# A hybrid encoder's fused stage: its large projection products set singly between groups of small products

## The chip, the core and the metric

The kernel runs on one core of one Trainium2 chip. The metric is device microseconds (us) of that core, from the start of the program to its end; lower is better. Three executions of the kernel before took 2320.78, 2325.97 and 2330.53 us, the median being 2325.97 us. TensorE is called PE in the profile, its weight loads PEld, VectorE DVE, ScalarE ACT, GpSimd POOL and SyncE SP.

## What is computed

The reference is one layer of a bidirectional encoder, run over a prompt of 1024 tokens and a sample of 512 with the same weights. The normed input `h` goes through one wide projection; its columns feed two recurrent mixers, an RWKV-7 one (8 heads of 64) and an HGRN2 one (4 heads of 128). Their outputs go through an output projection, then a mixture of 32 experts, and a last norm. Cut to what matters here:

```python
u = jnp.einsum('btd,dc->btc', h, w_in[i])            # all projections, 1024 -> D_IN
y_a = _rwkv7_mixer(...)                              # first columns of u
y_b = _hgrn2_mixer(u, ...)                           # last columns of u: q, two gates f, input i, gate g

def step(S, inp):                                    # inside _rwkv7_mixer, token by token, both directions
    r_t, w_t, k_t, v_t, kk_t, b_t = inp
    sa = jnp.einsum('dbhvk,dbhk->dbhv', S, -kk_t)
    S = S * w_t[..., None, :] + sa[..., None] * b_t[..., None, :] + v_t[..., None] * k_t[..., None, :]
    y_t = jnp.einsum('dbhvk,dbhk->dbhv', S, r_t)
    return S, y_t
```

The kernel doesn't go token by token: it takes 32 tokens as a chunk, in which the recurrence becomes a triangular system that is solved with small matrix products.

## The kernel before

The program has stages that run one after the other: the norm and the projections of the RWKV columns, then the stage that the change is in (`mix_rwkv_project_hgrn`), then the HGRN2 scan with the output projection, the routing, and the experts with the final norm.

**The fused stage** does two things at once. One is the RWKV recurrence over 48 chunks (`CHUNKS`), which is a chain: a chunk's state is needed by the next. The other is the HGRN projections, which nothing in the stage's recurrence needs: 18 columns of 128 channels (`COLS`) by three spans of 512 tokens are 54 units, and each unit is 8 products of 128x128 weights with 128x512 inputs, summed in one PSUM bank (`h_pp`, two of them). Their job is to fill PE while the chain waits for DVE and ACT.

**The order on PE is written out by hand.** The loop over `steps()` has 50 steps, `c` from -2 to 47. In a step three chunks are in work: `a = c + 2` gets its score products (`scores`, L1221) and the first two powers of the triangular inverse (`power` 0 and 1, lines L1229 and L1231, in `ps_a`); `b = c + 1` gets powers 2, 3 and 4 (L1231 and L1234, in `ps_b`); `c` gets the back end: `right` (L1246 and L1250) makes the right-hand side, `solve` (L1259 and L1262) applies the inverse and starts the output, `grow` (L1271 and L1275) updates the state and ends the output. Each of these is a group of 16 or 32 small products on 32x32, 64x32 or 64x64 pieces of the array. Between groups `project(it, lo, hi)` (L1202) issues the large products number `lo` to `hi` of the step.

**How many large products a step has** is set by `sent`: 16 are issued ahead (`BEGUN`), steps 0 to 15 have nine (`RATE`, `FULL` is 16), and the steps from 16 on have eight. In those, run 0 is empty, as `max(run - 1, 0)` says:

```python
def sent(step, run):
    return BEGUN + (RATE * step + run if step < FULL else
                    RATE * FULL + (RATE - 1) * (step - FULL) + max(run - 1, 0))
```

So `project(it, 0, 3)` is three products in the first steps and two later on. 32 steps with eight products have all three chunks (`c` from 14 to 45), and 14 steps with nine (`c` from 0 to 13). In six units of each of these two parts a projected block is also transposed on PE (`turned`, L1210, four passes each).

**What PE waits for.** `right` waits for the state and the output copy of the chunk before (DVE L1539, ACT L1405, `m_oacc`); `solve` for ACT's copy of the right-hand side (L1370, `m_rs`) and the finished inverse; `grow` for ACT's four copies of the solution (L1379, `m_v`); power 0 for DVE's transpose of the masked scores (L1544); each later power for DVE's copy and transpose of the power before (L1441, L1443). DVE and ACT take their work in an order written out in the same way. ACT empties a finished unit (`unit`) in the place that `done_in` gives by the run in which its last product falls. `logs` and `exps` (L1351 to L1360) turn the gates, with an ACT table load ahead of them, and stand ahead of the output copy `m_oacc` on ACT in the steps that have them.

Of the kernel before, what the change touches and what calls it, by code (L numbers as in the profile page):

```python
# [120 lines left out]
class Kernel:  # L121
# [799 lines left out]
    def mix_rwkv_project_hgrn(self, spent):  # L921
# [17 lines left out]
        with ExitStack() as ctx:  # L939
# [89 lines left out]
# [4 lines that stand above are left out]
# [5 lines left out]
            def done_in(step, lo, hi):  # L1038

                out = []  # L1040
                for n in range(UNITS):
                    k, s = divmod(n, SPANS)
                    for at, turned in ((KT * n + KT - 1, False), (KT * n + KT + 3, True)):
                        if sent(step, lo) <= at < sent(step, hi) and (not turned or COLS[k][1] == 1):
                            out.append((at, k, s, turned))
                return [o[1:] for o in sorted(out)]
# [11 lines left out]
            with nc.Block() as block:  # L1058
# [127 lines left out]
                def _(eng):  # L1186
# [4 lines left out]
                    def project(it, lo, hi):  # L1191

                        for p in range(sent(it, lo), sent(it, hi)):
                            n, c = divmod(p, KT)
                            k, s = divmod(n, SPANS)
                            if n >= UNITS:
                                return
                            if c == 0:
                                ko, so = divmod(n - 2, SPANS)
                                self.waits(eng, (w_loaded[k % 3], (k // 3 + 1) * 16) if s == 0 else None,  # L1200
                                           act_h.at("unit", place(ko, so, COLS[ko][1] == 1)) if n >= 2 else None)
                            last = nc.tensor.matmul(pp[n % 2][:], wcol[(k + 2) % 3][:, c], self.hT[:, c, span(s)], start=c == 0,  # L1202
                                                    stop=c == KT - 1)
                            if c == KT - 1:
                                last.then_inc(*pe_h.inc("unit"))
                            ki, si = divmod(n - 1, SPANS)
                            if c == 3 and COLS[ki][1] == 1:
                                self.waits(eng, act_h.at("unit", place(ki, si)))
                                for i in range(SPAN // P):
                                    last = nc.tensor.transpose(pp[1 - n % 2][:, i * P:(i + 1) * P],  # L1210
                                                               iraw[si][:, i * P:(i + 1) * P], self.ident[:])
                                last.then_inc(*pe_h.inc("unit"))
# [12 lines left out]
                    def power(ps, u, i):  # L1225
                        for j in range(PAIRS):
                            for q in quad:
                                if i == 0:
                                    last = nc.tensor.matmul(ps[q, j, 0:CH], pw[u][q, j], m0[q, j], start=True, stop=True)  # L1229
                                elif i < 4:  # L1230
                                    last = nc.tensor.matmul(ps[q, j, 0:2 * CH], pw[u][q, j], px[u][q, j], start=True,  # L1231
                                                            stop=True)
                                else:
                                    last = nc.tensor.matmul(ps[q, j, CH:2 * CH], pw[u][q, j], px[u][q, j, CH:],  # L1234
                                                            start=True, stop=True)
                        return last
# [42 lines left out]
                    for c, has_a, has_b, has_c in steps():  # L1279
                        it, a, b = c + 2, c + 2, c + 1  # L1280
                        if has_c:
                            right(c)
                        project(it, 0, 3)
                        if has_b:
                            self.waits(eng, dve_a.at("turn2", b))
                            power(ps_b, b % 2, 2).then_inc(*pe_b.inc("I2"))
                        if has_c:
                            solve(c)
                        if has_a:
                            scores(a)  # L1290
                        project(it, 3, 4)
                        if has_c:
                            grow(c)
                        if has_b:
                            self.waits(eng, dve_b.at("turn3", b))
                            power(ps_b, b % 2, 3).then_inc(*pe_b.inc("I3"))
                        project(it, 4, 6)
                        if has_a:
                            self.waits(eng, dve_a.at("P0", a))
                            power(ps_a, a % 2, 0).then_inc(*pe_a.inc("I0"))  # L1300
                        project(it, 6, 9)
                        if has_b:
                            self.waits(eng, dve_b.at("turn4", b))
                            power(ps_b, b % 2, 4).then_inc(*pe_b.inc("I4"))
                        if has_a:
                            self.waits(eng, dve_a.at("turn1", a))
                            power(ps_a, a % 2, 1).then_inc(*pe_a.inc("I1"))

                @block.scalar
                def _(eng):  # L1310
# [55 lines left out]
                    for c, has_a, has_b, has_c in steps():  # L1366
                        it, a = c + 2, c + 2
                        if has_c:
                            self.waits(eng, pe_c.at("R", c))
                            nc.scalar.activation(rs[:].rearrange("p (i w) v -> p w i v", w=2), ps_ru, ACT.Copy  # L1370
                                                 ).then_inc(*act_c.inc("r"))
                        for k, s, turned in done_in(it, 0, 3):
                            unit(k, s, turned)
                        if has_c:
                            self.waits(eng, pe_c.at("UO", c))
                            for q in range(P // CH):
                                d = q % 2
                                out = vz[c % 2][quad[q], d * PAIRS:(d + 1) * PAIRS].rearrange("p (i w) v -> p w i v", w=2)
                                last = nc.scalar.activation(out, ps_ru[quad[q]], ACT.Copy)  # L1379
                            last.then_inc(*act_c.inc("u"))  # L1380
                        if has_a:
                            self.waits(eng, pe_s.at("S", a))
                            rows(a, 1)
                            self.waits(eng, dve_a.at("mask0", a))
                            rows(a, 0)
                            self.waits(eng, dve_a.at("mask1", a))
                            for q in range(P // CH):
                                d = q % 2
                                last = nc.scalar.activation(m0[quad[q]], sm[a % RING][quad[q], d * PAIRS:(d + 1) * PAIRS, 0:CH],
                                                            ACT.Copy)  # L1390
                            last.then_inc(*act_a.inc("m0"))
                        for k, s, turned in done_in(it, 3, 4):
                            unit(k, s, turned)
                        for m in range(2 * PAIRS):
                            if it == whole(m) + 1:
                                logs(m)
                            if it == whole(m) + 3:
                                exps(m, 0)
                                exps(m, 1)
                            if it == whole(m) + 4:  # L1400
                                exps(m, 2)
                                decays(m)
                        if has_c:
                            self.waits(eng, dve_c.at("grown", c), (out_stored, 16 * 4 * (c // 4 - 1)) if c >= 8 else None)
                            nc.scalar.activation(oacc[c // 4 % 2][:, c % 4], ps_x[:, :, M * RH:M * RH + 2 * RH], ACT.Copy  # L1405
                                                 ).then_inc(*act_c.inc("O"))
                        for k, s, turned in done_in(it, 4, RATE):
                            unit(k, s, turned)
# [1744 lines left out]
```

## Time and profile before

| | |
|---|---|
| median of three executions | 2325.97 us |
| the profiled execution | 2317.24 us |
| its span, first to last instruction | 2315.7 us |
| PE busy over the span | 2215.1 us (96%), 28004 passes |
| DVE, ACT, POOL busy | 45%, 31%, 18% |
| the 832 passes of L1202 | 414.0 us busy |
| mean granted TensorE clock | 0.984 of full speed |

An f32 product is shown as two passes, so a group of 16 products reads x32, and one large product reads x2. The profile is one execution, and takes a pass's end from a model: a busy PE isn't a PE at its peak. That is why the sums below go from the start of one group to the start of the next, and not by busy time. "issue" as the reason of an idle time means that the engine waited for nothing that the profile shows.

### The profile page before, as it was taken

Reading aid. Unit: us, or ns where it says so; the run is one execution under the profiler, and the core shown is the slowest. Engines: PE = TensorE matmul, PEld = TensorE weight load, DVE = VectorE, ACT = ScalarE, POOL = GpSimd, SP = SyncE. Lnnn points to the kernel's source line nnn. Section 1 sums busy time; section 2 is a strip of 40 time slices with the busy share of each in tenths; the row PEclk is TensorE's granted clock in tenths of the full one; section 3 lists DMA queues with packets and bytes.
Section 4 is the critical chain, followed back from the end, with each engine's and each line's share of the span. In section 5 each row is a group of like instructions: output and inputs, shape, how many; then the busy total and the mean of one; then the engine's idle time right before and its main releaser. Section 6 shows DMA issues by size and latency. Waiting matters only on the chain. (4 is left out here: it accounts for less than half of the span.)

```text
span 2315.7 us, 64509 instructions
## 1 busy us (share of the span) xinstructions
PE 2215.1 (96%) x28004; PEld 1453.8 (63%) x28004; DVE 1032.3 (45%) x2221; ACT 717.5 (31%) x1446; POOL 407.9 (18%) x506
## 2 busy tenths in 40 slices
PE   7999999999999999999997999998999999999996
PEld 4444445445555555555556766756888888888884
DVE  3336767833654654644656765655211111111114
ACT  4224545623454543543642322222000000000003
POOL 1012222310000000000002120013524333233231
PEclk9999999999999999999998999998999999999998
DMA  4103444443333333333338754262999999999997
GB/s 144 37 23 128 153 147 137 167 113 93 94 105 88 91 103 94 94 104 89 84 107 258 233 169 132 97 236 70 363 381 335 357 364 328 354 357 335 353 335 293
DMA packets 359966, 436.66 MB, mean 189 GB/s; under 512 B 164994, under 2 KB 296198, under 8 KB 351536
## 3 DMA queue, kind: packets, MB, share of 16 engines
q1 hardware_dynamic: 343232, 397.94, 50.5%
q0 software_dynamic: 14384, 35.19, 6.0%
q8 instruction: 192, 3.15, 0.6%
q10 hardware_dynamic: 2112, 0.01, 0.1%
q14 instruction: 46, 0.38, 0.1%
HBM read 329.84 MB, written 104.50 MB: 188 GB/s over the span
## 5 line engine op out<-in xcount | busy, mean ns | idle before, releaser
L1202 PE MATMUL h_pp<-hT,r_wcol 128*128 128x512 f32 x832 | 414.0, 620 | 3.3 <-ACT h_iraw L1317 3.3
L2925 PEld LDWEIGHTS e_ps_gu<-e_xT,e_wu 128*128 128x128 f32 x2048 | 233.6, 192 | 14.3 <-issue 14.3
L2925 PE MATMUL e_ps_gu<-e_xT,e_wg 128*128 128x128 f32 x2048 | 235.2, 276 | 0.0
L2925 PE MATMUL e_ps_gu<-e_xT,e_wu 128*128 128x128 f32 x2048 | 233.8, 275 | 0.0
L2925 PEld LDWEIGHTS e_ps_gu<-e_xT,e_wg 128*128 128x128 f32 x2048 | 232.5, 193 | 0.4 <-DVE e_xT L3043 0.4
L2934 PE MATMUL e_ps_y<-e_wd,e_hid 128*128 128x512 f32 x512 | 225.1, 592 | 0.8 <-DVE e_hid L3097 0.8
L1202 PEld LDWEIGHTS h_pp<-hT,r_wcol 128*128 128x128 f32 x832 | 141.8, 190 | 124.6 <-issue 109.4
L522 PE MATMUL h_pp<-hT,r_wcol 128*128 128x512 f32 x480 | 209.1, 593 | 1.3 <-DVE hT L794 1.3
L3050 DVE TENSOR_SCALAR e_y<-e_ps_y,e_row 128x512 f32<-128x512 f32 x31 | 23.3, 750 | 325.0 <-PE e_ps_y L2934 325.0
L2934 PEld LDWEIGHTS e_ps_y<-e_wd,e_hid 128*128 128x128 f32 x512 | 94.8, 190 | 108.8 <-issue 107.1
L522 PEld LDWEIGHTS h_pp<-hT,r_wcol 128*128 128x128 f32 x480 | 90.3, 191 | 109.7 <-issue 108.1
L2989 ACT ACTIVATE e_silu<-e_ps_gu 128x512 f32<-128x512 f32 x31 | 18.5, 597 | 410.3 <-PE e_ps_gu L2925 396.6
L2718 POOL DMA_INDIRECT e_x<-h,e_idx x128 | 124.6, 973 | 55.6 <-issue 29.5
L2286 PE MATMUL o_ps_out<-o_wout,y 128*128 128x512 f32 x288 | 129.4, 594 | 4.0 <-DVE y L2520 4.0
L2041 POOL MEMSET g_mask<- 128x256 f32 x1 | 0.3, 312 | 735.3 <-POOLq L1058 735.3
L1379 ACT ACTIVATE m_v<-m_ps_x 32x256 f32<-32x256 f32 x192 | 71.9, 374 | 147.0 <-PE m_ps_x L1262 145.3
L3057 DVE TENSOR_TENSOR e_hid<-e_ps_gu,e_silu 128x512 f32<-128x512 f32 x31 | 21.4, 691 | 204.7 <-PE e_ps_gu L2925 204.7
L776 POOL TENSOR_TENSOR r_spans<-r_spans 128x512 f32<-128x512 f32 x24 | 42.0, 1768 | 370.6 <-DVE r_spans L866 370.6
L522 PE MATMUL r_pp<-hT,r_wcol 128*128 128x512 f32 x240 | 105.4, 592 | 0.0
L2286 PEld LDWEIGHTS o_ps_out<-o_wout,y 128*128 128x128 f32 x288 | 52.2, 190 | 58.6 <-issue 58.6
L522 PEld LDWEIGHTS r_pp<-hT,r_wcol 128*128 128x128 f32 x240 | 45.4, 190 | 56.4 <-issue 56.4
L2985 ACT ACTIVATE e_y<-e_ps_y,e_row 128x512 f32<-128x512 f32 x31 | 21.3, 688 | 184.0 <-PE e_ps_y L2934 184.0
(428 smaller groups left out, 3398.3 us busy)
## 6 DMA issues: line engine op xcount, KB each, us to landing
e_wg<-in_moe_w_gate_dram SPq DMA_DIRECT2D x32, 2048.0 KB
e_wu<-in_moe_w_up_dram SPq DMA_DIRECT2D x32, 2048.0 KB
e_wd<-in_moe_w_down_dram SPq DMA_DIRECT2D x32, 2048.0 KB
r_wcol<-in_w_in_dram SPq DMA_DIRECT2D x35, 512.0 KB, 4.7
ar<-r_ar SPq DMA_DIRECT2D x24, 512.0 KB, 2.7
kb<-r_kb SPq DMA_DIRECT2D x24, 512.0 KB, 2.8
m_ar<-ar SPq DMA_DIRECT2D x48, 256.0 KB, 4.7
m_kb<-kb SPq DMA_DIRECT2D x48, 256.0 KB, 3.5
```

The lines of the kernel that those rows point to most:

```text
L522: last = nc.tensor.matmul(pp[k % SPANS][:], wcol[q][:, c], self.hT[:, c, s * SPAN:(s + 1) * SPAN], start=c == 0, stop=c == KT - 1)
L776: nc.gpsimd.tensor_tensor(gx[d][:], gi[d][:], sg[d][:], ALU.subtract).then_inc(*pool_aux.inc(f"gx{d}"))
L1202: last = nc.tensor.matmul(pp[n % 2][:], wcol[(k + 2) % 3][:, c], self.hT[:, c, span(s)], start=c == 0, stop=c == KT - 1)
L1379: last = nc.scalar.activation(out, ps_ru[quad[q]], ACT.Copy)
L2286: last = nc.tensor.matmul(ps_out[:, h * SPAN:(h + 1) * SPAN], y[:, k, tile(FINISHED[n])], wout[:, k, h * SPAN:(h + 1) * SPAN], start=k == ...
L2718: self.nc.gpsimd.indirect_dma_start(self.e_x[u][:, g], None, self.h2.rearrange("t (q e) -> (t q) e", q=4), bass.IndirectOffsetOnAxis(ap=se ...
L2925: last = nc.tensor.matmul(ps[:, q * P:(q + 1) * P], w[u][:, c, q * P:(q + 1) * P], xT[u][:, c * P:(c + 1) * P], start=c == 0, stop=c == KT ...
L2934: last = nc.tensor.matmul(ps_y[:, n * 512:(n + 1) * 512], hid[u][:, q * P:(q + 1) * P], wd[u][:, q, n * 512:(n + 1) * 512], start=q == 0, ...
L2985: return nc.scalar.activation(y[u][:, 0:512], ps_y[:, 0:512], ACT.Copy, scale=gate[u])
L2989: made = nc.scalar.activation(silu[:], ps_g, ACT.Silu)
L3050: return nc.vector.tensor_scalar(y[u][:, 512:], ps_y[:, 512:], gate[u], None, ALU.mult)
L3057: made = nc.vector.tensor_tensor(hid[u][:], ps_u, silu[:], ALU.mult)
```

## The change

Each of the nine runs of a step gets a place of its own. Before, `project` was called with (0, 3), (3, 4), (4, 6) and (6, 9); now it is called nine times, with one run each, between all groups. The number of products of a step, their order among themselves, and the order of the groups among themselves stay. On ACT the emptying of a unit that ends in run 2 moves behind the four copies of `solve`, since run 2 now comes after `solve`; that concerns two units in the whole stage. DVE, POOL and SP keep their order.

```diff
                         if has_c:
                             right(c)
-                        project(it, 0, 3)
+                        project(it, 0, 1)
                         if has_b:
                             self.waits(eng, dve_a.at("turn2", b))
                             power(ps_b, b % 2, 2).then_inc(*pe_b.inc("I2"))
+                        project(it, 1, 2)
                         if has_c:
                             solve(c)
+                        project(it, 2, 3)
                         if has_a:
                             scores(a)
                         project(it, 3, 4)
                         if has_c:
                             grow(c)
+                        project(it, 4, 5)
                         if has_b:
...
                             power(ps_b, b % 2, 3).then_inc(*pe_b.inc("I3"))
-                        project(it, 4, 6)
+                        project(it, 5, 6)
                         if has_a:
...
                             power(ps_a, a % 2, 0).then_inc(*pe_a.inc("I0"))
-                        project(it, 6, 9)
+                        project(it, 6, 7)
                         if has_b:
...
                             power(ps_b, b % 2, 4).then_inc(*pe_b.inc("I4"))
+                        project(it, 7, 8)
                         if has_a:
...
                             power(ps_a, a % 2, 1).then_inc(*pe_a.inc("I1"))
+                        project(it, 8, 9)
...
-                        for k, s, turned in done_in(it, 0, 3):
+                        for k, s, turned in done_in(it, 0, 2):
                             unit(k, s, turned)
...
                             last.then_inc(*act_c.inc("u"))
+                        for k, s, turned in done_in(it, 2, 3):
+                            unit(k, s, turned)
```

The first place is PE's program in a step with nine products, from `right` (L1246, L1250) by power 2 (L1231), `solve` (L1259, L1262) and `scores` (L1221) to `grow` (L1271, L1275). Before:

```order
L1246 MATMUL m_ps_x<-m_v,m_sm 32x64 x16
L1250 MATMUL m_ps_x<-m_state,m_ar 32x64 x16
L1202 MATMUL h_pp<-hT,r_wcol 128x512 x3
L1231 MATMUL m_ps_b<-m_px,m_pw 32x64 x16
L1259 MATMUL m_ps_x<-m_rs,m_xt 32x64 x16
L1262 MATMUL m_ps_x<-m_state,m_ar 32x64 x16
L1221 MATMUL m_ps_s<-m_ar,m_kb 64x128 x16
L1202 MATMUL h_pp<-hT,r_wcol 128x512
L1271 MATMUL m_ps_x<-m_v,m_kbt 64x64 x16
```

And the same stretch of PE's program in the changed kernel:

```order
L1246 MATMUL m_ps_x<-m_v,m_sm 32x64 x16
L1250 MATMUL m_ps_x<-m_state,m_ar 32x64 x16
L1202 MATMUL h_pp<-hT,r_wcol 128x512
L1231 MATMUL m_ps_b<-m_px,m_pw 32x64 x16
L1202 MATMUL h_pp<-hT,r_wcol 128x512
L1259 MATMUL m_ps_x<-m_rs,m_xt 32x64 x16
L1262 MATMUL m_ps_x<-m_state,m_ar 32x64 x16
L1202 MATMUL h_pp<-hT,r_wcol 128x512
L1221 MATMUL m_ps_s<-m_ar,m_kb 64x128 x16
L1202 MATMUL h_pp<-hT,r_wcol 128x512
L1271 MATMUL m_ps_x<-m_v,m_kbt 64x64 x16
```

The three products behind `right` became one there, one between power 2 and `solve`, and one between `solve` and `scores`.

The second place is the end of any step on PE: power 3 (L1231 in `ps_b`), power 0 (L1229), power 4 (L1234), power 1 (L1231 in `ps_a`), and the next step's `right`. Before:

```order
L1231 MATMUL m_ps_b<-m_px,m_pw 32x64 x16
L1202 MATMUL h_pp<-hT,r_wcol 128x512 x2
L1229 MATMUL m_ps_a<-m_m,m_pw 32x32 x16
L1202 MATMUL h_pp<-hT,r_wcol 128x512 x3
L1234 MATMUL m_ps_b<-m_px,m_pw 32x32 x16
L1231 MATMUL m_ps_a<-m_px,m_pw 32x64 x16
L1246 MATMUL m_ps_x<-m_v,m_sm 32x64 x16
```

In the changed kernel:

```order
L1231 MATMUL m_ps_b<-m_px,m_pw 32x64 x16
L1202 MATMUL h_pp<-hT,r_wcol 128x512
L1229 MATMUL m_ps_a<-m_m,m_pw 32x32 x16
L1202 MATMUL h_pp<-hT,r_wcol 128x512
L1234 MATMUL m_ps_b<-m_px,m_pw 32x32 x16
L1202 MATMUL h_pp<-hT,r_wcol 128x512
L1231 MATMUL m_ps_a<-m_px,m_pw 32x64 x16
L1202 MATMUL h_pp<-hT,r_wcol 128x512
L1246 MATMUL m_ps_x<-m_v,m_sm 32x64 x16
```

Powers 4 and 1 and `right`, which stood in one piece, are now apart, and a product more stands ahead of power 3.

The third place is the beginning of a step with eight products, where run 0 is empty. In the changed kernel:

```order
L1246 MATMUL m_ps_x<-m_v,m_sm 32x64 x16
L1250 MATMUL m_ps_x<-m_state,m_ar 32x64 x16
L1231 MATMUL m_ps_b<-m_px,m_pw 32x64 x16
L1202 MATMUL h_pp<-hT,r_wcol 128x512
L1259 MATMUL m_ps_x<-m_rs,m_xt 32x64 x16
L1262 MATMUL m_ps_x<-m_state,m_ar 32x64 x16
L1202 MATMUL h_pp<-hT,r_wcol 128x512
L1221 MATMUL m_ps_s<-m_ar,m_kb 64x128 x16
```

Here power 2 follows `right` at once, where two products stood between them before, and the two products stand around `solve`.

## Rows read from the trace of the kernel before

**Rows 1.** Two stretches: length, busy (instructions) of PE, PEld, DVE, ACT, POOL; PEclk, DMA, GB/s.

```profile
508.31:721.59 213.28, 211.74 (x5677) 123.57 (x5666) 105.99 (x303) 94.55 (x220) 0.00 (x0) 1.00 0.37 94
721.59:1197.47 475.88, 460.56 (x12830) 269.99 (x12825) 257.03 (x725) 225.78 (x511) 0.00 (x0) 1.00 0.36 93
```

**Rows 2.** Timeline of PE, one eight-product step: start us, busy us, line, tile, passes.

```profile
1066.89 0.65 PE L1246 MATMUL m_ps_x<-m_v,m_sm 32*32 32x64 f32 x32
1067.47 0.45 PE L1250 MATMUL m_ps_x<-m_state,m_ar 64*32 64x64 f32 x32
1067.86 1.98 PE L1202 MATMUL h_pp<-hT,r_wcol 128*128 128x512 f32 x4
1069.77 0.65 PE L1231 MATMUL m_ps_b<-m_px,m_pw 32*32 32x64 f32 x32
1070.24 0.62 PE L1259 MATMUL m_ps_x<-m_rs,m_xt 32*32 32x64 f32 x32
1070.80 0.45 PE L1262 MATMUL m_ps_x<-m_state,m_ar 64*32 64x64 f32 x32
1071.18 1.10 PE L1221 MATMUL m_ps_s<-m_ar,m_kb 64*64 64x128 f32 x32
1072.21 1.13 PE L1202 MATMUL h_pp<-hT,r_wcol 128*128 128x512 f32 x2
1073.27 0.69 PE L1271 MATMUL m_ps_x<-m_v,m_kbt 64*64 64x64 f32 x32
...
1074.50 0.65 PE L1231 MATMUL m_ps_b<-m_px,m_pw 32*32 32x64 f32 x32
1075.08 1.98 PE L1202 MATMUL h_pp<-hT,r_wcol 128*128 128x512 f32 x4
1076.99 0.45 PE L1229 MATMUL m_ps_a<-m_m,m_pw 32*32 32x32 f32 x32
1077.38 2.84 PE L1202 MATMUL h_pp<-hT,r_wcol 128*128 128x512 f32 x6
1080.15 0.45 PE L1234 MATMUL m_ps_b<-m_px,m_pw 32*32 32x32 f32 x32
1080.42 0.65 PE L1231 MATMUL m_ps_a<-m_px,m_pw 32*32 32x64 f32 x31
1080.87 0.24 PE L1246 MATMUL m_ps_x<-m_v,m_sm 32*32 32x64 f32 x2
```

**Rows 3.** Timeline of PE, one nine-product step: where it begins and ends.

```profile
645.44 0.65 PE L1246 MATMUL m_ps_x<-m_v,m_sm 32*32 32x64 f32 x32
...
660.27 0.24 PE L1246 MATMUL m_ps_x<-m_v,m_sm 32*32 32x64 f32 x2
```

**Rows 4.** Waits of PE, 721.59 to 1197.47 us: us in total, times, longest.

```profile
PE m_ps_s L1221 <- issue: 3.6, 6, 1.2
...
PE m_ps_x L1246 <- issue: 1.0, 2, 0.7
PE m_ps_x L1275 <- issue: 0.4, 1, 0.4
```

**Rows 5.** Waits of PE, 508.31 to 721.59 us.

```profile
PE m_ps_x L1246 <- issue: 1.4, 1, 1.4
```

**Rows 6.** Waits of PE, 1197.47 to 1223 us, the last two steps.

```profile
PE m_ps_x L1271 <- ACT m_v L1379: 1.2, 2, 0.7
```

**Rows 7.** PE lines, 721.59 to 1197.47 us: the transposes; passes, busy us, mean ns.

```profile
L1210 PE MATMUL h_pp<-ident,h_iraw 128*128 128x128 f32 x24 | 3.6, 272 | 0.0
```

**Rows 8.** DMA queues, 721.59 to 1197.47 us: packets, MB, share of 16 engines.

```profile
q8 instruction: 101, 1.65, 1.5%
```

**Rows 9.** Timelines of ACT and DVE in the step of Rows 2.

```profile
1068.05 0.38 ACT L1370 ACTIVATE m_rs<-m_ps_x 128x256 f32<-128x256 f32 x1 [1.22 <-PE m_ps_x L1250]
...
1076.89 0.31 DVE L1443 STREAM_TRANSPOSE m_pw<-m_px 128x128 f32<-128x128 f32 x1
```

**Rows 10.** Timeline of ACT ahead of 630.50 us, where the wait of Rows 5 ends.

```profile
630.04 0.36 ACT L1405 ACTIVATE m_oacc<-m_ps_x 128x256 f32<-128x256 f32 x1
```

## The prediction

> **What bounds the kernel now.** I read the busy time by stretch first. In the two long parts of the fused stage, the 14 steps with nine products and the 32 with eight, PE is busy for 211.74 of 213.28 us and 460.56 of 475.88 us, at the full granted clock (1.00) in both; DVE and ACT are busy for half of it [rows 1]. So PE sets the stage's pace: what a step costs is the time in which PE gets through its instructions, and a wait that the change covers is worth only what PE stands still now.
>
> Then I read the timeline of PE over a whole step, from the start of `right` to the next: 1080.87 - 1066.89 = 13.98 us with eight products [rows 2], 660.27 - 645.44 = 14.83 us with nine [rows 3]. No gap is in either. They are clean steps: 32 x 13.98 = 447.4 us, but the eight-product part took 475.88 us [rows 1], 28.5 us more. The 14 nine-product steps took 213.28 us against 14 x 14.83 = 207.6 us, 5.7 us more. The transposes explain 3.6 us in each part at most [rows 7].
>
> The waits of PE come third. In the eight-product part "issue" is the reason of nearly all: seven rows, the largest 3.6 us in 6 times, the smallest 0.4 us, together 14.7 us in 26 times [rows 4]. They count less than PE loses, because each starts behind a pass's modelled end, some 0.2 us after its start. In the nine-product part one such row of weight is left, 1.4 us ahead of `right` [rows 5], and that one isn't like the others: ACT's output copy ran from 630.04 to 630.40 us and `right` began at 630.50 us [rows 10]. `right` waits for that copy, so I count it, and the two waits before L1246 in the other part (1.0 us) [rows 4], as waits for ACT.
>
> That leaves 28.5 - 3.6 - 1.2 = 23.7 us in the eight-product part and 5.7 - 3.6 - 1.5 = 0.6 us in the other (0.1 us added per wait for the modelled tail), 24.3 us in all, in which PE lacks instructions. I take them for late instruction blocks: in that part queue q8 brings 101 packets, 1.65 MB, so 16 KB each [rows 8], and PE works off 12830 passes and 12825 weight loads [rows 1], 254 instructions for a packet. A group of 64 passes with 64 weight loads is half a block.
>
> **What the change costs: visits.** I call a visit one stretch of large products between small groups. One product's visit lasts 1072.21 to 1073.27 = 1.06 us, two products' 1.91 us (1067.86 to 1069.77), three products' 2.77 us (1077.38 to 1080.15) [rows 2]. Each further product adds 0.855 us, so each visit costs 0.20 us beyond its products. A nine-product step goes from four visits to nine, an eight-product step from four to eight, as its first run is empty: 1.00 and 0.80 us.
>
> **What it costs: junctions that were smooth.** Where a group is followed by a large product instead of a group of the same tile size, it ends later. Power 2 into `solve` takes 0.47 us (1069.77 to 1070.24), power 3, of the same shape, into a large product 0.58 us (1074.50 to 1075.08): +0.11. Power 4 into power 1 takes 0.27 us, power 0, of the same shape, into a large product 0.39 us: +0.12. Power 1 into `right` takes 0.45 us, against the same 0.58 us: +0.13 [rows 2]. `solve` into `scores` changes the tile size already: its 0.38 us (1070.80 to 1071.18) is what `right`'s like-shaped L1250 takes into a large product (1067.47 to 1067.86, 0.39) [rows 2], so nothing is added, and I take the same for `grow` into power 3. The sum is 0.36 us in each step.
>
> The page TensorEngine Tiling (Array Packing) of the Trainium skill, section Tiling Modes, speaks against this change: a switch of the tiling mode drains the engine. By its count a nine-product step gets eight more switches; the trace agrees, 1.36 us being 0.17 us for each.
>
> **The sum of the costs.** 14 steps x 1.36 = 19.0 us; 32 x 1.16 = 37.1 us; the second step, without a back end, 3 x 0.20 + 0.25 = 0.9 us; the last but one, without a front, 0.6 us; the first and the last none, since their visits stay three. Together +57.6 us, all on PE, which nothing hides.
>
> **What it gives back.** Late instruction blocks: PE now uses up blocks in bursts. From power 4 to the end of `scores`, 256 passes or two blocks, it takes 0.27 + 0.45 + 0.97 + 1.91 + 2.44 = 6.04 us with eight products and 6.90 us with nine [rows 2]. The first sort of step loses 23.7 us in 32 steps, the second 0.6 us in 14: somewhere between, the blocks come in time. After the change the same stretch lasts 0.39 + 1.06 + 0.58 + 1.06 + 0.97 + 0.58 + 1.06 + 0.94 + 1.06 + 1.03 = 8.7 us even with eight products. So I take 23.3 of the 24.3 us as gone; the ends are 0 and 24.3 us. Output copy: `right` comes 0.7 to 0.9 us later after `scores`, so 1.8 of the 2.7 us of waits goes. Solution copy: in the last two steps, without `scores`, `grow` waits 1.2 us [rows 6]; now two products stand there: -1.2 us.
>
> **New waits.** The distance that shrinks most is from `right` to `solve`, with eight products from 2.38 to 0.58 + 1.06 = 1.64 us. ACT's copy ends 1068.43 - 1067.86 = 0.57 us after `right` [rows 2, 9]. From power 3 to power 4 it shrinks from 5.07 to 0.39 + 2 x 1.06 = 2.5 us. Today DVE's transpose for power 4 ends at 1077.20, 2.1 us after power 3 [rows 2, 9], held up by the state's update, which waits for `grow`; as power 3 comes a product later behind `grow`, that falls to 1.1 to 2.1 us. Power 1 to power 2 falls to 1.06 + 0.97 = 2.0 us, with three DVE operations like that transpose (0.31 us) in it [rows 9]. All others keep their distance or gain. I take 0 here; the bounds are 0 and 0.4 us in each step with extra DVE or ACT work, I take some 12 of them, 5 us. Two unit copies on ACT move behind `solve`'s copies, where `grow` has a product's time more than before; that costs nothing. SP and DMAs keep their order.
>
> **Sum:** 57.6 - 23.3 - 1.8 - 1.2 = +31.3 us, +1.3%. Against the profiled execution's 2317.2 us (span 2315.7 and 1.5 around it) that is 2348.5 us; that execution is 8.7 us below the median of the runs shown, 2325.97, so the median to expect is 2357 us.
>
> **Rivals.**
> - The pauses stay. They are no late blocks, or a block's coming doesn't depend on the pace: 57.6 - 3.0 = +54.6 us, 2381 us. For it: that the timeline doesn't show what PE lacks. Against it: the 23.7 us against 0.6 us of the two kinds of step. The page Runtime: NRT & Kernel Launch of the Trainium skill, section Instruction fetch mechanics, holds that going over a block's end is mostly hidden, which leads here; the trace as I read it disagrees, with 24.3 us. Chance 0.14.
> - New waits: DVE's queue decides, if power 4's operand comes later than 2.5 us after power 3 in most steps, say by 0.5 us in 46: 31 + 23 = +54 us, 2380 us. Against it: the 2.1 us above. Chance 0.05.
> - Faster, or even. The mechanism is that a lone product hides its switches: the next group's weight loads and the drain of the group before go on beside it, on PE, in all 203 further visits. With its junctions a visit costs 57.6 / 203 = 0.28 us above; the point from which the change gains is 26.3 / 203 = 0.13 us. At half the price it gives 28.8 - 26.3 = +2.5 us, 2328 us, at a quarter 14.4 - 26.3 = -11.9 us, 2314 us. For it: that today's trace has few lone products between unlike groups. Against it: those that it has pay the same 0.20 us as the visits of two and three [rows 2]. Chances 0.06 and 0.03.
>
> That the order doesn't change as said is excluded: it is written out by hand.
>
> **The numbers.** The forecast has 0.72: +16 to +45 us with the pauses mostly gone. A measurement of this kernel can tell about 0.5%, 12 us. Slower by more than that: 0.72 + 0.14 + 0.05 = 0.91; within it 0.06; faster 0.03. The range starts at 2342 us (+16) and ends at 2383 us, which takes in the case where all pauses stay.
>
> **What would show it.** In the changed profile: one-product visits of 1.06 us, nine or eight to a step; power 2 and power 1 taking 0.58 us, power 4 0.39 us; clean steps of 16.2 and 15.1 us; "issue" waits in the eight-product steps of under 3 us; no wait for DVE or ACT above 0.2 us on power 4, power 2 or `solve`. The forecast is wrong if lone products overlap with the groups (visits under 0.95 us), if the issue waits stay above 10 us, or if PE waits for DVE.

## The result, and the profile after

The changed kernel takes 2356.25 us, the median of 2355.05 to 2358.95 in four executions; the kernel before took 2325.61 us beside it. The ratio is 1.0149, 95% interval 1.0128 to 1.0169: slower by 1.3 to 1.7%, some 35 us. The two medians alone stand 30.6 us apart (1.0132), which lies inside that interval. 2357 us was forecast, 31 us more than before. The profiled executions are 2356.24 and 2317.24 us.

The two long parts of the stage in the profile of the changed kernel; the columns are those of [rows 1]:

```profile
507.21:738.19 230.98, 230.09 (x5654) 119.74 (x5653) 105.74 (x303) 94.92 (x219) 0.00 (x0) 1.00 0.34 86
738.19:1232.60 494.41, 489.57 (x12826) 260.74 (x12825) 259.34 (x725) 228.52 (x511) 0.00 (x0) 1.00 0.35 89
```

PE is busy for 489.57 of 494.41 us in the eight-product steps, a larger share than before, and the stretch is 18.5 us longer. The extra time isn't seen as idling: it lies in the switches, which the busy time counts as work. The nine-product steps grew by 17.7 us. The granted clock is 1.00 in both, as before.

A clean step with eight products in the timeline of PE of the changed kernel answers to [rows 2]:

```profile
1187.17 0.65 PE L1246 MATMUL m_ps_x<-m_v,m_sm 32*32 32x64 f32 x32
...
1188.14 0.65 PE L1231 MATMUL m_ps_b<-m_px,m_pw 32*32 32x64 f32 x32
1188.72 1.12 PE L1202 MATMUL h_pp<-hT,r_wcol 128*128 128x512 f32 x2
1189.77 0.65 PE L1259 MATMUL m_ps_x<-m_rs,m_xt 32*32 32x64 f32 x32
1190.35 0.45 PE L1262 MATMUL m_ps_x<-m_state,m_ar 64*32 64x64 f32 x32
1190.74 1.12 PE L1202 MATMUL h_pp<-hT,r_wcol 128*128 128x512 f32 x2
1191.79 1.10 PE L1221 MATMUL m_ps_s<-m_ar,m_kb 64*64 64x128 f32 x32
...
1199.24 0.45 PE L1234 MATMUL m_ps_b<-m_px,m_pw 32*32 32x32 f32 x32
1199.62 1.13 PE L1202 MATMUL h_pp<-hT,r_wcol 128*128 128x512 f32 x2
1200.68 0.65 PE L1231 MATMUL m_ps_a<-m_px,m_pw 32*32 32x64 f32 x32
1201.26 1.13 PE L1202 MATMUL h_pp<-hT,r_wcol 128*128 128x512 f32 x2
1202.32 0.37 PE L1246 MATMUL m_ps_x<-m_v,m_sm 32*32 32x64 f32 x12
```

The step takes 15.15 us against 13.98. Each lone product's visit is 1.05 to 1.06 us (1188.72 to 1189.77, 1199.62 to 1200.68), power 2 now takes 0.58 us, power 4 0.38, power 1 0.58. No group waits for DVE or ACT here.

The waits of PE in the changed kernel, from 738.19 to 1232.60 us, answer to [rows 4]:

```profile
PE m_ps_x L1262 <- issue: 3.8, 4, 1.4
PE m_ps_s L1221 <- issue: 1.0, 3, 0.5
```

These are all, 4.8 us in 7 times, where there were 14.7 us in 26 times. The waits ahead of `right` [rows 4, 5] and of `grow` in the last two steps [rows 6] are gone; in the nine-product part 0.8 us are left, once, inside `grow`.

Step by step, from the starts of `right` (the third line is the two parts' time less their clean steps; differences are of the times before rounding):

| part of the stage | before | after | difference | forecast |
|---|---|---|---|---|
| 14 clean nine-product steps | 207.6 | 226.8 | +19.2 | +19.0 |
| 32 clean eight-product steps | 447.4 | 484.5 | +37.1 | +37.1 |
| pauses, waits and transposes in both | 34.2 | 14.1 | -20.1 | -25.1 |
| first two steps and last two | 48.4 | 47.5 | -1.0 | +0.3 |
| whole stage | 737.6 | 772.8 | +35.3 | +31.3 |

### The profile page after: what moved, and what is told of

The parts are those of the page before. It is cut to its first block and busy times, and to the rows that moved or that the text cites. A ratio compares the mean times of both kernels' runs of the same rounds, so it can differ in the third digit from the quotient of the medians.

```text
span 2354.7 us, 64509 instructions
## 1 busy us (share of the span) xinstructions
PE 2265.7 (96%) x28004; PEld 1443.0 (61%) x28004; DVE 1033.1 (44%) x2221; ACT 721.3 (31%) x1446; POOL 407.9 (17%) x506
## 5 line engine op out<-in xcount | busy, mean ns | idle before, releaser
L1202 PE MATMUL h_pp<-hT,r_wcol 128*128 128x512 f32 x832 | 465.6, 645 | 3.3 <-ACT h_iraw L1322 3.3
L522 PE MATMUL h_pp<-hT,r_wcol 128*128 128x512 f32 x480 | 209.3, 593 | 1.3 <-DVE hT L794 1.3
L3057 DVE TENSOR_SCALAR e_y<-e_ps_y,e_row 128x512 f32<-128x512 f32 x31 | 23.3, 751 | 324.7 <-PE e_ps_y L2941 313.5
L522 PEld LDWEIGHTS h_pp<-hT,r_wcol 128*128 128x128 f32 x480 | 90.3, 191 | 110.0 <-issue 108.3
L1202 PEld LDWEIGHTS h_pp<-hT,r_wcol 128*128 128x128 f32 x832 | 125.5, 188 | 48.0 <-issue 16.6
L2996 ACT ACTIVATE e_silu<-e_ps_gu 128x512 f32<-128x512 f32 x31 | 18.5, 597 | 410.4 <-PE e_ps_gu L2932 410.4
L1438 DVE TENSOR_TENSOR m_sm<-m_ps_s,m_mask 128x256 f32<-128x256 f32 x96 | 39.5, 423 | 116.9 <-PE m_ps_s L1221 115.5
```

The lines of the kernel that those rows point to most:

```text
L522: last = nc.tensor.matmul(pp[k % SPANS][:], wcol[q][:, c], self.hT[:, c, s * SPAN:(s + 1) * SPAN], start=c == 0, stop=c == KT - 1)
L1438: nc.vector.tensor_tensor(by_dir(sm[a % RING][:, w::2]), by_dir(ps_s[:, w, :, 0:2 * CH]), mask[:].unsqueeze(2).broadcast_to((P, 2, 2, 2 * ...
```

## The experiments

Every kernel was timed beside the kernel before on the same chip. "Block pauses" below are counted from the trace's starts of passes: at each 127th pass, the time by which the next pass is late, summed over the stage where it is over 0.25 us; that is 20.2 us in the kernel before and 7.1 us in the changed one.

**The second half of the change alone.**

```diff
-                        project(it, 6, 9)
+                        project(it, 6, 7)
...
                             power(ps_b, b % 2, 4).then_inc(*pe_b.inc("I4"))
+                        project(it, 7, 8)
...
                             power(ps_a, a % 2, 1).then_inc(*pe_a.inc("I1"))
+                        project(it, 8, 9)
```

> The kernel before with the change's second half alone: runs 6, 7 and 8 stand singly around powers 4 and 1; the runs ahead stay (0, 3), (3, 4), (4, 6). Theory (visits cost 0.20 us, smooth junctions 0.11 to 0.13 us, the pauses are late instruction blocks that go when PE's pace is even): two more visits and the junctions behind powers 4 and 1 cost 0.40 + 0.25 = 0.65 us in 46 full steps, +30 us; a clean eight-product step takes 14.62 us. Powers 4 and 1 and right no longer stand in one piece, so most of the 24 us of pauses goes (some 15 of them): +13 to +17 us against before in the fused stage. Rival, the pauses don't depend on pace: they stay, +30 us. Rival, lone products hide their switches: clean steps at 13.98 us and no more than before.

Measured: 2341.45 us, ratio 1.0087 (1.0064 to 1.0109); the stage grew by 17.6 us, where 13 to 17 were expected. A clean eight-product step takes 14.61 us, as worked out. Block pauses fell to 13.4 us, less than expected. The rival that lone products hide their switches falls.

**The first half alone.**

```diff
-                        project(it, 0, 3)
+                        project(it, 0, 1)
...
                             power(ps_b, b % 2, 2).then_inc(*pe_b.inc("I2"))
+                        project(it, 1, 2)
...
                             solve(c)
+                        project(it, 2, 3)
...
+                        project(it, 4, 5)
...
                             power(ps_b, b % 2, 3).then_inc(*pe_b.inc("I3"))
-                        project(it, 4, 6)
+                        project(it, 5, 6)
```

The change on ACT, which belongs to run 2, is in it too.

> The change's first half alone: runs 0 to 5 stand singly, runs 6 to 8 stay together ahead of powers 4 and 1. Theory: three more visits with nine products and two with eight, and the junction behind power 2: 0.71 us in 14 steps and 0.51 us in 32, +26 us; a clean eight-product step takes 14.49 us. From power 4 to the end of scores two instruction blocks are used up in 0.27 + 0.45 + 0.97 + 0.58 + 1.06 + 0.94 + 1.06 + 1.03 = 6.4 us, little more than the 6.0 us of before, so many of the pauses stay (10 to 20 of 24 us): +14 to +24 us. Rival, pauses independent of pace: +26 us. Together with the other half's clean-step cost it gives the whole change's 1.17 us per eight-product step.

Measured: 2356.69 us, ratio 1.0147 (1.0120 to 1.0174); the stage grew by 33.1 us, well over the 14 to 24 expected. So half of the change costs as much as the whole. The timeline of PE shows one of its worst places:

```profile
882.90 0.45 PE L1234 MATMUL m_ps_b<-m_px,m_pw 32*32 32x32 f32 x32
...
884.20 0.45 PE L1250 MATMUL m_ps_x<-m_state,m_ar 64*32 64x64 f32 x32
884.76 0.52 PE L1231 MATMUL m_ps_b<-m_px,m_pw 32*32 32x64 f32 x21
888.31 0.41 PE L1231 MATMUL m_ps_b<-m_px,m_pw 32*32 32x64 f32 x11 [3.02 <-issue]
888.65 1.21 PE L1202 MATMUL h_pp<-hT,r_wcol 128*128 128x512 f32 x2
889.79 1.08 PE L1259 MATMUL m_ps_x<-m_rs,m_xt 32*32 32x64 f32 x32
890.80 0.68 PE L1262 MATMUL m_ps_x<-m_state,m_ar 64*32 64x64 f32 x32
891.41 1.88 PE L1202 MATMUL h_pp<-hT,r_wcol 128*128 128x512 f32 x2
```

Powers 4 and 1, `right` and power 2 now stand in one piece of 160 passes, as run 0 is empty. PE used up a block in about 2 us there and then stood 3.02 us in the middle of a group. Three things were missed in the expectation. First, such pauses are longer, not just as many: block pauses are 21.7 us. Second, from `right`'s L1250 to power 2 it now takes up to 0.57 us and not 0.38, in nearly every eight-product step: power 2 follows power 1 so closely that it waits for DVE's transpose, 0.06 us behind whose end it starts (32 x some 0.17 = 5 us), which the waits don't list since it hides behind modelled ends. Third, the granted clock, in the stretches of this kernel (length, busy time of PE, PEld, DVE, ACT, POOL, then PEclk):

```profile
880.00:889.00 9.00, 5.86 (x192) 3.55 (x179) 1.93 (x8) 0.98 (x2) 0.00 (x0) 1.00 0.70 180
889.00:893.30 4.30, 4.30 (x72) 1.85 (x73) 0.56 (x3) 1.50 (x4) 0.00 (x0) 0.60 0.50 138
```

Behind the 3 us pause the mean granted clock is 0.60, that is, mostly the lower level of 1.2 GHz; the product's two passes at 891.41 last 1.82 us until `scores` starts and not 1.06. Behind the stage's first steps there are three such places in this kernel, and none in the kernel before or the changed one. A pause doesn't always bring this: with four visits of two (last run below) the mean is 0.50 from 1043.80 to 1047.20 us, behind a pause of some 2 us, but with 32 tiny products (below) it stays 1.00 behind the longest of all pauses, 3.16 us, as this stretch shows:

```profile
1017.71:1022.00 4.29, 4.29 (x106) 2.52 (x106) 2.86 (x9) 2.76 (x5) 0.00 (x0) 1.00 0.07 15
```

**Only the pace, not the number of visits.** In the eight-product steps another run is the empty one.

```diff
-                                RATE * FULL + (RATE - 1) * (step - FULL) + max(run - 1, 0))
+                                RATE * FULL + (RATE - 1) * (step - FULL) + run - (run > 7))
```

> The kernel before with one thing changed: in the steps with eight products the empty run is run 7 and not run 0, so three products follow right and two stand ahead of power 4, where it was two and three. Visits, junctions, products and instructions are the same in number. Theory of late instruction blocks: from power 4 to the end of scores PE takes 6.9 us and not 6.0 us, as in the nine-product steps, which hardly pause; clean steps stay at 13.98 us, the 24 us of pauses fall to under 10 us, and the kernel gains 12 to 20 us (0.5 to 0.9%); right comes 0.86 us earlier after scores, so waits for ACT's output copy may rise by 1 to 2 us. Rival, the pauses don't depend on pace: the same time as before within 0.2%, with some 24 us of pauses elsewhere in the step.

Measured: 2311.37 us, ratio 0.9957 (0.9942 to 0.9972), 10 us less, where 12 to 20 were expected. Clean steps stay at 13.97 us; the same instructions with one product moved in each step make the kernel faster. So pauses do depend on the pace. They fell from 20.2 to 11.6 us, less than forecast here. The waits of PE in the eight-product part show what took its share back:

```profile
PE m_ps_x L1271 <- issue: 3.4, 4, 1.7
PE m_ps_x L1246 <- issue: 3.2, 3, 1.4
```

The second row is the wait ahead of `right`, 1.0 us before [rows 4].

**Is it the place in the instruction stream?** Tiny products whose results nobody reads were put ahead of the stage's loop on PE, 64 in the first run and 32 in the second.

```diff
+                    for i in range(64):
+                        q = quad[i % 4]
+                        nc.tensor.matmul(ps_a[q, i // 16, 0:CH], self.ident[q, q], self.ident[q, q], start=True, stop=True)
```

> The kernel before with 64 further tiny products (128 passes, 128 weight loads less than two microseconds in all) at the head of the fused stage on PE, whose results nobody reads. Theory of late blocks: pauses come only where the running number of passes on PE stands at one place of a count of 127, the place that they have in the kernel before (62 or 63 over a multiple of 127), and the groups and steps in which they fall change. Rival, a wait that belongs to a group or to a DMA of the step: pauses stay with their groups and steps, and their pass numbers move by 128.

> The run with 64 further products couldn't tell the theories apart: their 128 passes and 128 weight loads are one whole block of instructions, so what stands at a block's end stayed the same. Here 32 such products (64 passes, 64 weight loads, half a block) stand at the head of the fused stage. Theory of late blocks: the pauses again fall where the running number of passes is 62 to 64 over a multiple of 127, so in other groups than in the kernel before, half a block away; their sum stays between 10 and 26 us. Rival, a wait that belongs to a group of the step: the pauses stay with their groups, and their numbers fall at 126 or 0 over a multiple of 127.

The run with 64 (2321.40 us, one execution) was badly chosen: 128 passes and as many weight loads are just a block, so both theories let the pauses stay with their groups. Its pauses fall on 63 or 64 over a multiple of 127. The run with 32 (2321.76 us, one execution) tells them apart. Some numbers of late passes, and what is over a multiple of 127:

```
before        6031 (62)   7556 (63)   8318 (63)   10476 (62)  11112 (63)  12000 (62)  15176 (63)
with 64       6159 (63)   7684 (64)   8446 (64)   10604 (63)  11240 (64)  12128 (63)  15304 (64)
with 32       6540 (63)   7302 (63)   8445 (63)   10476 (62)  11239 (63)  12001 (63)  15302 (62)
```

A pause that belongs to a group would stand at 126 or 0 in the last line. It stands where the blocks end, in other groups than before. Their sum is about 27 us in this one execution, a little over the 10 to 26 expected; where in the step a block ends may matter as well as the pace. The largest is in the midst of `grow`, by the timeline of PE with 32 products:

```profile
1013.87 0.68 PE L1271 MATMUL m_ps_x<-m_v,m_kbt 64*64 64x64 f32 x28
1017.71 0.33 PE L1271 MATMUL m_ps_x<-m_v,m_kbt 64*64 64x64 f32 x4 [3.16 <-issue]
```

**What a block needs.** The trace has the packets of the queue of [rows 8] as well. In the kernel before every block pause ended 1.2 to 1.6 us after one of its 16 KB packets did, and where PE paused, it was 4.0 to 5.0 us from the block's first pass to the pause's end, median 4.36. Worked out for every block of the stage, 145 in each kernel:

```
kernel                  used up in under 4 us: blocks, paused     4 us or more: blocks, paused    pauses us
before                                68, 25                               77, 4                    20.2
changed                               15, 6                               130, 2                     7.1
first half alone                      30, 18                              115, 2                    21.7
second half alone                     54, 16                               91, 2                    13.4
run 7 empty                           47, 14                               98, 1                    11.6
four visits of two                    48, 5                                97, 6                     7.6
```

So PE pauses mostly in blocks that it uses up in under 4 us, but most of those pass without a pause, 43 of 68 in the kernel before: the 4.4 us are the figure of blocks that paused, not the time that every block needs. The packets tell them apart. Set in order, one packet to each block's end, a packet's end and 1.4 us more lies 3.7 us behind the block's first pass in the median and anywhere from 0.5 to 5.0 us in the kernel before. Where that moment comes over 0.25 us after PE is through with the block, PE pauses: this names all but four of some hundred pauses in the six kernels of the table, and only one of the more than 700 other blocks. Of the blocks used up in under 4 us in the kernel before, those that paused had a packet that started 1.9 us behind the first pass on average, the others one at 0.4 us.

The section Instruction fetch mechanics of the page Runtime: NRT & Kernel Launch of the Trainium skill has it that the next block is fetched while the current one runs; the trace agrees for some nine packets in ten of the kernel before, which start behind the current block's first pass. That the crossing is mostly hidden, as it also says, holds here by count, with 116 of 145 crossings without a pause, but the other 29 cost 20.2 us.

**Two versions that follow from it.** ACT's output copy ahead of the gates' `logs` and `exps`, once with run 7 empty, once with the visits spread anew:

```diff
+                        if has_c:
+                            self.waits(eng, dve_c.at("grown", c), (out_stored, 16 * 4 * (c // 4 - 1)) if c >= 8 else None)
+                            nc.scalar.activation(oacc[c // 4 % 2][:, c % 4], ps_x[:, :, M * RH:M * RH + 2 * RH], ACT.Copy
+                                                 ).then_inc(*act_c.inc("O"))
                         for m in range(2 * PAIRS):
                             if it == whole(m) + 1:
                                 logs(m)
...
-                        if has_c:
-                            self.waits(eng, dve_c.at("grown", c), (out_stored, 16 * 4 * (c // 4 - 1)) if c >= 8 else None)
-                            nc.scalar.activation(oacc[c // 4 % 2][:, c % 4], ps_x[:, :, M * RH:M * RH + 2 * RH], ACT.Copy
-                                                 ).then_inc(*act_c.inc("O"))
```

> The run with run 7 empty, and ACT's output copy ahead of the gates' logs and exps. Theory: the waits ahead of right (some 5 us in that run) go and nothing else changes: 13 to 15 us less than before, 3 to 5 us less than with run 7 empty alone. Rival: ACT now stands waiting for DVE's sum ahead of the logs, the gates come later, and the stage is as long or longer than with run 7 empty alone.

Measured: 2306.94 us, ratio 0.9939 (0.9915 to 0.9962). The waits ahead of `right` are gone from the waits of PE, the stage is 15.1 us shorter than before and 5.1 us shorter than with run 7 empty alone, as expected; that is by one profiled execution of each, and the two ratios' intervals overlap.

The second version, on PE:

```diff
                             solve(c)
+                        project(it, 3, 5)
                         if has_a:
                             scores(a)
-                        project(it, 3, 4)
...
-                        project(it, 4, 6)
+                        project(it, 5, 7)
...
-                        project(it, 6, 9)
...
                             power(ps_b, b % 2, 4).then_inc(*pe_b.inc("I4"))
+                        project(it, 7, 9)
```

On ACT the emptying of units follows the new runs.

> Four visits as before, but spread so that few blocks of 127 passes are used up fast: three (with eight products two) behind right, two behind solve, two ahead of power 0, two behind power 4; powers 0 and 4 stand together, and grow follows scores at once. ACT's output copy moves ahead of the gates' logs and exps, as right would else wait for it. Theory: a block comes about 4.4 us after the one before was begun, and PE pauses for what is missing; clean eight-product steps take 13.9 to 14.1 us, block pauses fall from 20 us in the stage to 8 to 14 us, waits ahead of right vanish (2.9 us): 8 to 14 us less than before, against 10 us less for the run with run 7 empty. Rival: power 4 now stands close behind power 0 and waits for DVE (over 0.3 us in many steps), and nothing is gained over before.

Measured: 2296.37 us, ratio 0.9896 (0.9874 to 0.9918): 1.0% faster than the kernel before, 24 us where 8 to 14 were expected, and by the two medians 2.5% under the changed one, beside which it didn't run. Its timeline of PE where `scores` meets `grow`, and its eight-product part:

```profile
1096.85 1.98 PE L1202 MATMUL h_pp<-hT,r_wcol 128*128 128x512 f32 x4
1098.77 1.10 PE L1221 MATMUL m_ps_s<-m_ar,m_kb 64*64 64x128 f32 x32
1099.69 0.64 PE L1271 MATMUL m_ps_x<-m_v,m_kbt 64*64 64x64 f32 x32
1100.27 0.67 PE L1275 MATMUL m_ps_x<-m_v,m_sm 64*32 64x64 f32 x32
```

```profile
720.95:1176.76 455.81, 449.25 (x12840) 266.96 (x12832) 254.70 (x724) 229.02 (x511) 0.00 (x0) 1.00 0.37 97
```

`scores` takes 0.92 us ahead of `grow` (both 64x64) where it took 1.03 ahead of a product, and L1271 0.58 where it took 0.62; clean steps take 13.77 us, a little under what was expected. The part takes 455.81 us against 475.88 [rows 1]: 6.6 us by shorter steps (32 x 0.21), the rest by fewer pauses and waits. What was missed in the expectation are the shorter steps; what the new spread gave apart from ACT's copy wasn't run alone. The rival has a small share: power 4 waits for DVE for 1.1 us in 3 times.

## Why the forecast held, and which step was off

1. **Visits and junctions** were right in mechanism and size. Clean steps came to 16.20 and 15.15 us where 16.2 and 15.1 were worked out, and the second half alone to 14.61 us where 14.62 was. `solve` has an extra that was left out: power 2's neighbour ended smoothly before, and L1259 now takes 0.58 us and not 0.56, 1 us in all. The rule cited of the page TensorEngine Tiling (Array Packing) of the Trainium skill, section Tiling Modes, that a change of mode drains the engine, fits the last run's trace from the other side too: with no mode change between `scores` and `grow`, `scores` takes 0.11 us less. That draining is what the 0.20 us of a visit buy isn't shown by a run.
2. **Late blocks** were right in mechanism and too large in size. The term was -23.3 us with the output copy's -1.8; the two and the transposes' share measured -20.1 us in place of -25.1, and block pauses alone fell by 13 us (20.2 to 7.1). The step that failed is the measure: "From power 4 to the end of `scores`, 256 passes or two blocks" was compared, 6.04 us against 8.7 us, while what counts is each single block against the coming of the next one's packet. With run 0 empty `right` and power 2 form a piece of 96 passes (0.97 + 0.58 us, from 1187.17 to 1188.72), and a block that holds it is used up in 3.0 to 3.5 us. 15 of 145 blocks are still faster than 4 us. The sign of "issue" waits under 3 us was missed accordingly: 4.8 us.
3. **Output copy and solution copy**: right. No wait ahead of `right` or of `grow` in the last two steps is left.
4. **New waits**: right for this change, with none in the table. The first half alone shows how near it was: without run 8 between power 1 and `right`, power 2 waits for DVE in nearly every eight-product step.
5. **The sum**: the stage grew by 35.3 us where 31.3 were forecast. The profiled executions differ by 39.0 us; the 3.7 us outside the stage are 5.2 us more between its end and the experts (391.9 us before, 397.2 after), less 1.5 us elsewhere. That stretch took 388.9 to 396.5 us in the seven other kernels with PE's order there unchanged. The two medians differ by 30.6 us, nearer to the forecast than its steps are; the ratio, 1.0149, stands for 35 us. That 2357 us was met to within 1 us is luck: the profiled executions grew by 7.7 us more than the sum, and the 8.7 us added for the median didn't come again, as the changed kernel's profiled execution lies on its median.

What stays open: why a block's packet starts sometimes 2 us ahead of the block's first pass and sometimes 2.6 us behind it (3.8 us in the changed kernel), so that some blocks of over 4 us still pause (two in the changed kernel, 6 with four visits of two) and many of under 4 us don't. With run 7 empty and with four visits of two nearly as many blocks are used up in under 4 us (47 and 48), but 14 pause in the one and 5 in the other. Whether other DMA traffic sets this wasn't tried. The block pauses are from one profiled execution of each kernel.

## What to carry to other kernels

Count how often PE changes between large and small products, and price it from one visit of one product against a run of several: 0.2 us a visit and 0.11 us for each smooth junction is what 203 further visits cost here, and even spacing doesn't give it back. Pauses named "issue" at equal distances in the instruction stream are missing instructions: spread small products so that few blocks of some 254 instructions are used up in under 4 us (84 of 262 such blocks paused in the six kernels, 17 of 608 slower ones), by moving products, not by adding visits. Before spacing groups out, see what stands behind the later of two waits on ACT or DVE: here one copy moved ahead of long work gave 5 us of the stage in the profiled executions.

## What the runs showed of the hardware

- PE used its instructions faster than they came: 127 passes and their weight loads used up in 3.5 to 4.1 us went with pauses of 0.3 to 1.3 us in the kernel before, where the packet of the next block came late, and some 2 us for a block went with a pause of 3.0 us with the first half alone.
- Behind a 3.0 us pause in a stage that is otherwise dense the mean granted clock of the next 4.3 us was 0.60, so an instruction that comes late can be paid for a second time. It isn't always: behind a 3.16 us pause with 32 tiny products the clock stayed at 1.00.
- A trace can lack an idle time that is there: power 2's wait of 0.17 us for DVE doesn't stand among the waits, as passes' modelled ends cover it; the starts of two groups show it.
